# Expert lookup in blocks: the U rows of a token tile first, then its V rows one token at a time

**Trace summary.** The page is one execution under the profiler, slowest core; times in us unless marked ns, Lnnn a source line. Parts: engine busy times, 40 slices in busy tenths (PEclk is TensorE's granted clock), DMA queues, the critical chain, the costliest instruction groups (busy, mean ns, idle before and its releaser), DMA issues.

```text
span 2587.8 us, 26580 instructions
## 1 busy us (share of the span) xinstructions
PE 2109.7 (82%) x7116; PEld 1111.9 (43%) x7116; DVE 1259.6 (49%) x2894; ACT 504.9 (20%) x1274; POOL 1301.4 (50%) x1228
## 2 busy tenths in 40 slices
PE   7999997997999999888888787676676666776767
PEld 5864443576888646334334333222222222222223
DVE  2114332252101145675576567567567557557653
ACT  2223222452000012121121211212112112111112
POOL 0003221000000016677777777777777777777775
PEclk9999998988999999899999999999999999999999
DMA  6213222105222028899999999999999999999998
GB/s 199 66 49 103 82 83 93 66 1 173 73 73 74 19 68 320 300 375 371 374 369 378 379 345 381 379 348 354 360 358 339 363 335 343 371 360 343 392 374 335
DMA packets 264701, 657.67 MB, mean 254 GB/s; under 512 B 27479, under 2 KB 116504, under 8 KB 264607
## 3 DMA queue, kind: packets, MB, share of 16 engines
q0 software_dynamic: 160768, 572.60, 59.1%
q1 hardware_dynamic: 103847, 83.97, 10.9%
HBM read 652.48 MB, written 4.18 MB: 254 GB/s over the span
## 4 chain that ended last, share of the span: by engine, by line
PE 42%; DMA 23%; issue 15%; POOL 10%; DVE 6%; ACT 1%; DVEq 1%; POOLq 1%; SPq 0%; ACTq 0%
PE bank L555 23%; DMA arena<-in_peer_v_dram,arena 19%; POOL arena L511 10%; PE bank L1024 10%; DMA arena<-in_peer_u_dram,arena 3%; PE bank L551 3%; PE bank L716 2%; PE bank L736 2%; DVE arena L1674 2%; DVEq L1621 1%; PE bank L717 1%; PE bank L878 1%; PE bank L802 1%; PE bank L822 0%; ACT arena L1054 0%
## 5 line engine op out<-in xcount | busy, mean ns | idle before, releaser
L1024 PE MATMUL bank<-arena 128*128 128x512 f32 x2176 | 1072.3, 623 | 391.8 <-DMA arena<-in_peer_v_dram,arena 351.3
L511 POOL DMA_INDIRECT arena<-in_peer_u_dram,arena x544 | 621.3, 1142 | 765.9 <-DVE arena L1661 581.4
L1674 DVE CUSTOM_DVE_ANT_0 arena<-arena 128x1024 f32<-128x1024 f32 x544 | 651.2, 1224 | 475.6 <-DMA arena<-in_peer_u_dram,arena 470.0
L1024 PEld LDWEIGHTS bank<-arena 128*128 128x128 f32 x2176 | 385.2, 193 | 1064.1 <-issue 909.6
L555 PE MATMUL bank<-arena 128*128 128x272 f32 (+8 forms) x2844 | 684.0, 399 | 29.5 <-DMA arena<-in_w_x_out_dram 11.1
L511 POOL DMA_INDIRECT arena<-in_peer_v_dram,arena x544 | 609.5, 1120 | 169.7 <-issue 130.4
L555 PEld LDWEIGHTS bank<-arena 128*128 128x128 f32 (+1 forms) x2844 | 513.7, 190 | 188.7 <-issue 75.3
L1054 ACT ACTIVATE arena<-bank 128x512 f32<-128x512 f32 (+16 forms) x315 | 139.9, 465 | 752.6 <-PE bank L555 428.4
L505 POOL DMA_DIRECT2D arena<-in_cache_k_rope_dram x128 | 69.0, 539 | 332.3 <-issue 332.3
L1305 ACT ACTIVATE arena<-arena 128x128 f32<-128x128 f32 x544 | 162.6, 387 | 14.0 <-DVE arena L1682 14.0
L551 PE MATMUL bank<-arena 128*128 128x128 f32 (+5 forms) x1048 | 130.8, 263 | 41.0 <-DVE arena L1405 10.5
(11 more groups left out here) (138 smaller groups left out, 1009.7 us busy)
## 6 DMA issues: line engine op xcount, KB each, us to landing
arena<-in_cache_kv_latent_dram SPq DMA_DIRECT2D x128, 128.0 KB, 2.0
arena<-in_w_in_dram SPq DMA_DIRECT2D x24, 512.0 KB, 5.9
arena<-in_w_peer_q_dram SPq DMA_DIRECT2D x20, 512.0 KB, 10.4
arena<-in_peer_u_dram,arena POOLq DMA_INDIRECT x544, 6.3
arena<-in_peer_v_dram,arena POOLq DMA_INDIRECT x544, 6.3
arena<-in_w_in_dram SPq DMA_DIRECT2D x6, 1024.0 KB, 6.7
arena<-in_cache_mem_k_dram SPq DMA_DIRECT2D x8, 512.0 KB, 4.2
arena<-in_cache_mem_v_dram SPq DMA_DIRECT2D x8, 512.0 KB, 5.6
```

The source lines that it names most:

```text
L511: pool.indirect_dma_start(out=ring[:, k % RING], out_offset=None, in_=table[0], in_offset=IndirectOffsetOnAxis(ap=ix, axis=0)).then_inc(la ...
L1024: last = pe.matmul(bank[:, 2 * b + c], diag[:, k], vring[:, k % RING, c * 512:(c + 1) * 512], start=(k == 0), stop=(k == 15))
L1674: dve.tensor_tensor_reduce(uring[:, k % RING], uring[:, k % RING], h[:], 1.0, 0.0, ALU.mult, ALU.add, act_a[:, k:k + 1]).then_inc(u_free, 1)
```

**Starting point.**

- time, median of 3: 2582.07 us
- profiled execution's span: 2587.8 us
- TensorE matmul busy: 2109.7 us (82%)
- VectorE busy: 1259.6 us (49%)
- ScalarE busy: 504.9 us (20%)
- GpSimd busy: 1301.4 us (50%)
- indirect and other software DMA: 572.60 MB, 59.1% of 16 engines' span
- moved by all queues: 657.67 MB, mean 254 GB/s

**Task.**

```python
v1, i1 = lax.top_k(s1, 16)          # 128 keys, per token and head
v2, i2 = lax.top_k(s2, 16)
cand = v1[..., :, None] + v2[..., None, :]
sc, sel = lax.top_k(cand, 16)       # 256 sums
idx = ...                           # (N, 128) expert numbers, i1*128 + i2 at sel
gate = jax.nn.softmax(sc, axis=-1)  # (N, 128)
...
a = gelu(einsum('cd,ckd->ck', hc, peer_u[ic]))
out = einsum('ck,ckd->cd', gc * a, peer_v[ic])
```

**Change tried.** The lookup goes tile by tile. For tile p all 128 U gathers come in one block, then all 128 V gathers. The U gathers are as before (one expert column, a row per token). A V gather now brings the 128 experts' rows of one token, so the expert numbers (`idT`) and the weights are transposed. For the product the stationary operand has 32 columns, of which only one is not zero (`zw`, the weights of token n in column n modulo 32), and goes to one of four column groups; each adds to its 32 partitions of PSUM. The diagonals of ScalarE are gone. One ring of 14 serves both kinds of gather. The loops are unrolled. The queries and scores of tile 0 are computed first, for all 16 key sets, and those of the other 416 tokens afterwards, so that 32 instead of 20 loads of `w_peer_q` are made. The sample tokens are the last tile, 32 U and 32 V gathers.

```diff
-RING = 8
-VCRED = 16 - RING
+RING = 14
+QUADS = P // 4
+def gather_order():
+    out = [("u", 0, k) for k in range(P)]
+    for p in range(TILES - 1):
+        out += [("v", p, n) for n in range(P)]
+        out += [("u", p + 1, k) for k in range(P if p < TILES - 2 else NS)]
+    return out + [("v", TILES - 1, n) for n in range(NS)]
...
 # GpSimd
-                for k in range(16):
-                    pool.wait_ge(u_free, it * 32 + (16 + k + 1))
-                    gather(uring, u_in, k, peer_u, idA[:, 16 + k:17 + k])
-                    pool.wait_ge(v_free, it * 32 + (k + 1 + VCRED))
-                    gather(vring, v_in, k, peer_v, idA[:, k:k + 1])
+            for s, (kind, p, n) in enumerate(ORDER):
+                if s == 8:
+                    pool.wait_ge(wo_ev, 2 * TILES)
+                    pool.memset(zw[:], 0.0).then_inc(z_zero, 1)
+                if s >= RING:
+                    was, pp, pn = ORDER[s - RING]
+                    if was == "u":
+                        pool.wait_ge(u_free, u_count(pp, pn))
+                    else:
+                        pool.wait_ge(v_free, v_quads(pp, pn))
+                if kind == "u":
+                    if n % 32 == 0:
+                        pool.wait_ge(id_next, 4 * p + n // 32 + 1)
+                    gather(s, peer_u, idU[:, p % 2, n:n + 1])
+                else:
+                    if n == 0:
+                        pool.wait_ge(idt_ev, p + 1)
+                    t = (n % 4) * (32 if p < TILES - 1 else 8) + n // 4
+                    gather(s, peer_v, idT[:, p % 2, t:t + 1])
...
 # TensorE
-                    for c in range(2):
-                        last = pe.matmul(bank[:, 2 * b + c], diag[:, k], vring[:, k % RING, c * 512:(c + 1) * 512],
-                                         start=(k == 0), stop=(k == 15))
-                    last.then_inc(v_free, 1)
+                for i in range(quads):
+                    at_slot = [PLACE["v", p, 4 * i + j] for j in range(4)]
+                    for s in at_slot:
+                        pe.wait_ge(land[s % RING], land0[s % RING] + 16 * (s // RING + 1))
+                    for c in range(2):
+                        for j in range(4):
+                            last = pe.matmul(bank[32 * j:32 * j + 32, 2 * (p % 2) + c], zw[:, 32 * j + i],
+                                             ring[at_slot[j] % RING][:, c * 512:(c + 1) * 512],
+                                             start=(i == 0), stop=(i == quads - 1))
+                    last.then_inc(v_free, 1)
...
 # ScalarE
-                for k in range(16):
-                    act.wait_ge(v_free, it * 32 + (16 * b + k + 1))
-                    act.activation(diag[:, k], ident[:, 1 if last_step else 0], ACT.Copy,
-                                   scale=wts[:, k:k + 1]).then_inc(diag_done, 1)
+                act.wait_ge(wt_mm, p + 1)
+                dst = zw.rearrange("p (j i) c -> p j (i c)", j=4)[:, :, 0:33 * w - 32:33]
+                src = bank[:, 5, 0:P] if p < TILES - 1 else blockT[:]
+                copy(dst, src.rearrange("p (j i) -> p j i", j=4)).then_inc(z_done, 1)
...
 # VectorE
+            for p in range(TILES - 1):
+                for q in range(4):
+                    pick(4 * p + q + 1)
+                    if p == 0 and q == 3:
+                        products(0, 96, 108)
+                        ids_out(0)
+                        products(0, 108, P)
+                    elif p >= 1 and p < TILES - 1 and q == 2:
+                        products(p, 64, 92)
+                        products(p, 92, 96)
+                    elif p >= 1 and q == 3:
+                        products(p, 96, 104)
+                        ids_out(p)
+                        products(p, 104, P)
+                    elif p >= 2 and q == 0:
+                        products(p, 0, 8)
+                        add_sum(p - 2)
+                        products(p, 8, 24)
+                        final_out(p - 2)
+                        products(p, 24, 32)
+                    else:
+                        products(p, 32 * q, 32 * q + 32)
+                weights(p)
```

More of the change, by code:

```diff
@@ L36 @@
 EH, NKEY, TOPK = 8, 128, 16
-ITS = 17
-RING = 8
-VCRED = 16 - RING
[L41 to L44, removed]
+RING = 14
+QUADS = P // 4
+QJ = 2 * EH
+REST = NT - P
 KV_UNITS = XH // 2 + H + SEQ // P
@@ L92, with u_count, v_quads, pcols @@
 ATT += [("mem", q, h, MEM) for q in range(4) for h in range(XH)]
+def gather_order():
[4 more added lines that the diff above has]
+    return out + [("v", TILES - 1, n) for n in range(NS)]
+ORDER = gather_order()
+PLACE = {entry: s for s, entry in enumerate(ORDER)}
+def u_count(p, k):
+    return P * p + k + 1
+def v_quads(p, n):
+    return QUADS * p + n // 4 + 1
+def pcols(p):
+    return slice(P * p, P * p + (NS if p == TILES - 1 else P))
 def att_groups():
@@ L240, in hybrid_step @@
         keys = at(50.25, [2, P])
[L241 to L246, removed]
+        ring = [at(61 + 4 * i, [D]) for i in range(8)] + [at(133 + 4 * i, [D]) for i in range(RING - 8)]
+        zw = at(93, [P, NS])
+        sc_0 = at(157, [QJ, NKEY])
+        sc_r = at(109, [3, QJ, NKEY])
+        sc_s = at(165, [4, NKEY])
+        hs = at(20, [D])
+        idU = at(1, [2, P], U32)
+        idF = at(54.5, [2, P])
+        idT = at(55.5, [2, P], U32)
+        gates = at(4.75, [2, P])
+        act_a = at(18, [2, P])
+        act_g = at(2, [P])
+        wts = at(2.5, [P])
+        blockT = at(3.0, [NS])
         cand = at(56.5, [2, 256])
@@ L460, in _ @@
             wq = w_peer_q[0].rearrange("(k p) h (a c) -> p k (h a) c", p=P, a=2)
[L461 to L465, removed]
-            sp.dma_start(gfin[:], final_norm.rearrange("(a d) -> a d", a=1).to_broadcast([P, D])).then_inc(ld_gain, 16)
[L468 to L474, removed]
+            for i in range(2 * QJ):
+                if i >= 3:
+                    sp.wait_ge(pq_mm, i - 2)
+                sp.dma_start(wpq[i % 3], wq[:, :, i % QJ]).then_inc(ld_pq[i % 3], 16)
+            sp.wait_ge(pq_mm, 2 * QJ)
+            sp.dma_start(gfin[:], final_norm.rearrange("(a d) -> a d", a=1).to_broadcast([P, D])).then_inc(ld_gain, 16)
+            sp.wait_ge(hs_zero, 1)
+            sp.wait_ge(wo_ev, 2 * TILES)
+            for j in range(4):
+                sp.dma_start(hs[32 * j:32 * j + 8], hall[8 * j:8 * j + 8, TILES - 1]).then_inc(ld_hs, 16)
+            for p in range(TILES - 1):
+                sp.wait_ge(f_out, p + 1)
+                sp.dma_start(y_p[0, p * P:(p + 1) * P], hn[:, p]).then_inc(st_y, 16)
+            sp.wait_ge(f_out, TILES)
+            ys = y_s.rearrange("b t d -> (b t) d")
+            for j in range(4):
+                sp.dma_start(ys[8 * j:8 * j + 8], hn[32 * j:32 * j + 8, TILES - 1]).then_inc(st_y, 16)
+            sp.wait_ge(st_y, 16 * (TILES + 3))
             sp.wait_ge(st_pool, 16 * (NB + 1))
@@ L540, in _, with gather @@
[L540 to L544, removed]
+                            land[s], 16)
+            def gather(s, table, ix):
+                pool.indirect_dma_start(out=ring[s % RING], out_offset=None, in_=table[0],
+                                        in_offset=IndirectOffsetOnAxis(ap=ix, axis=0)).then_inc(land[s % RING], 16)
+            for s, (kind, p, n) in enumerate(ORDER):
[17 more added lines that the diff above has]
+                    gather(s, peer_v, idT[:, p % 2, t:t + 1])
@@ L959, in turn_h, with first_queries, first_scores @@
                 pe.wait_ge(h_norm, i + 1)
+            def turn_h(i):
+                r = rows((i + 1) % TILES)
+                pe.wait_ge(h_norm, i + 1)
                 for c in range(2):
                     n = 2 * i + c
-                    if n >= 4:
-                        pe.wait_ge(hT_ev, n - 3)
+                    if n >= 2:
+                        pe.wait_ge(hT_ev, n - 1)
                     for k in range(4):
-                        last = turn(bank[:, 4 + n % 4, k * P:k * P + r], hn[0:r, i, (4 * c + k) * P:(4 * c + k + 1) * P], r)
+                        last = turn(bank[:, 4 + n % 2, k * P:k * P + r], hn[0:r, i, (4 * c + k) * P:(4 * c + k + 1) * P], r)
                     last.then_inc(hT_mm, 1)
+            def first_queries(q):
+                pe.wait_ge(hT_ev, 2)
+                if q >= 1:
+                    pe.wait_ge(pq_ev, q)
+                for a in range(4):
+                    j = 4 * q + a
+                    pe.wait_ge(ld_pq[j % 3], 16 * (j // 3 + 1))
+                    sum_k(bank[:, 6, a * P:(a + 1) * P], lambda k: wpq[j % 3][:, k], lambda k: hnT[:, k, pcols(0)],
+                          DK).then_inc(pq_mm, 1)
+            def first_scores(q):
+                pe.wait_ge(key_ev, 1)
+                pe.wait_ge(pq_ev, q + 1)
+                if q >= 1:
+                    pe.wait_ge(sc_ev, q)
+                for a in range(4):
+                    last = pe.matmul(bank[:, 7, a * P:(a + 1) * P], qp[:, q % 2, a * P:(a + 1) * P], keysT[:, a % 2],
```

(221 more changed lines are left out.)

218 lines of the change are left out of this document (64 added, 154 removed).

**Estimate beforehand.** The prediction took DMA to bound the lookup before, and VectorE the U blocks after. Four tiles +60 us, start +30, last tile +15, full rings -20 made +85: 2,665 us, range 2,580 to 2,800.

**Outcome.** Slower: a run takes 5.2% more time than it did.

The kernel after takes 2714.36 us (median of 4 runs, 2706.51 to 2716.31), the one before 2584.32 us on the same chip: a ratio of 1.0515, 95% interval 1.0483 to 1.0546. It is slower by about 130 us, where +85 us was forecast.

What follows compares the result with a forecast made beforehand.

Steps and rivals of the forecast that it cites:

- The forecast of the U block: Lookup, U block: products 147 us plus choices 66 to 88 us, at least 213 us; 15 us for slow ring refill, 228 us.
- the first one, that the DMA engines bound the kernel before: Lookup before: DMA engines busy 0.95 of the time at 349 GB/s, one gather 1.50 us on average, 1.43 us without pauses.
- 1.40 us a gather as the best: Lookup after: time the transfers need per gather, giving 180 us for a U block's 128 gathers.
- 165 us plus 5 us of hand-over: Lookup, V block: 118 gathers at 1.40 us, 165 us, after 5 us for gelu, transpose and spread.
- +30 us were set aside: Start of the lookup: first choice and later first block, with all sixteen queries of tile 0 first, add 30 us.
- 4 x 384: Lookup before: each of four tiles taken as 384 us, from 256 gathers at 1.50 us.
- the 20 us taken off for blocks that begin with a full ring: Lookup after: blocks that start with a full ring were to save 20 us.
- the last tile: End of the lookup: the last short tile and its unhidden tail were to add 15 us.
- the V product would be bound by TensorE: V block: if column groups do not overlap, about 2 us a gather and over 2,900 us in all; taken as unlikely.
- The faster outcome of 2,540 us: Lookup: U block at VectorE's 213 us, V block at GpSimd's 1.25 us a gather; chance of ending faster 0.14.

**Why the prediction was right in direction and 45 us short.**

**What is the main cause.** The kernel after is 130 us slower because VectorE's three or four choices of experts (21 to 22 us each) sit between the 128 products of a U block, and a ring of 14 buffers can't carry them over. A U block holds at least 147 us of products and 63 us of choices and took 232 to 239 us (the first one, with four choices and a wait for its first product, 269 us), while in a V block VectorE stood idle for at least 138 of 162 us. Before, the same 128 gathers took 183 to 192 us, the first ones 212 us. In the profile the U blocks lost 196 us and the V blocks gave back 93 us. With the choices moved into the V block, and blocks and all work kept, the kernel took 2517.9 us, 196 us less than the kernel after and 61 us less than the kernel before, and U blocks 1 to 3 took 165 to 188 us: that shows it.

**The forecast of the U block** (128 products, three or four choices, and 15 us for the slowly refilling ring: 228 us) was right in its mechanism and nearly in size: 232 to 239 us. Making each choice in two pieces of 9 and 13 us, with 16 products between, gave 225 to 227 us and 47 us in all; so the ring's standstill is the smaller part and the sum of VectorE's work the larger one.

**The step that failed is the first one, that the DMA engines bound the kernel before.** The prediction took a DMA busy share of 0.95 at 349 GB/s as near saturation and 1.40 us a gather as the best (its own division gave 1.43 us; no row gives 1.40, nor the 118 gathers that it counted in a V block of 128). In V blocks the same engines moved 399 to 404 GB/s, and a gather took 1.27 us; with the choices moved away, U rows, fetched just as before, came at 408 GB/s. What filled the stage before was GpSimd's issuing: 1230.83 us for 1,088 gathers plus 0.30 us between each two, 1,557 of 1,609 us, 97%. A gather's issue takes 0.94 us and 0.30 us when no product runs on VectorE, 1.24 us together. Before, an issue took 1.13 us on average, stretched by products, in V blocks 0.95 us: that makes 0.18 of the 0.21 us by which a gather got quicker; the rest is less waiting for free buffers. That GpSimd's issuing was the limit before is read from these sums. No run tested it, and the chain of work that ended last in the kernel before goes from 1200 to 2560 us over V rows in flight for 33%, over gaps between instructions for 22%, over GpSimd for 16% and over TensorE's V product for 14%, so the ring of 8 V buffers may have had a part in it.

By this step the V blocks were forecast too long: 165 us plus 5 us of hand-over (gelu, transpose, spread), against 162 to 164 us measured. The hand-over did not show, since the ring took V gathers meanwhile.

**The start was under-sized.** +30 us were set aside for the choice ahead of the first product and the queries of tile 0. Measured, the first product began at 1019.4 us instead of 979.5 us, 40 us later (21 us are the choice; most of the rest are TensorE's queries and scores for two further groups of keys of tile 0, about 9 us each, ahead of the last residual product), and the first U block, which holds U gathers alone, took 58 us more than the first 128 gathers before.

**The errors partly cancelled, and that is luck.** In the profiled executions 117 us came instead of 85. Too low in the forecast were the first U block and the late start (280 us against 228 + 30, 22 us), the three other U blocks (22 us together), the speed of the kernel before (its four tiles took 1521 us, not 4 x 384, which makes 15 us) and the 20 us taken off for blocks that begin with a full ring, a saving that no block shows. Too high were the V blocks (31 us), the last tile (+15 us forecast, +4 us measured) and some 3 us of rounding. The medians lie 13 us further apart than the two profiled executions, which is spread between executions.

**The rivals.** That the V product would be bound by TensorE did not happen: a group of four tokens took 1.92 to 3.7 us in a period of 5.12 us. The faster outcome of 2,540 us needed U blocks at VectorE's 213 us and V blocks at GpSimd's 1.25 us a gather; the second half came true within 2% (1.27 us), the first did not (232 us and more), and the late start was not in that sum.

**An expectation that fell in between.** Putting U and V gathers in turn again, with all else of the change kept, was expected to win 90 us and won nothing (2717.6 us). Spreading VectorE's work does not help when a 21 us choice outlasts a ring of 14 gathers of 1.24 to 1.28 us and the ring is shared in issue order, so that V gathers wait behind U slots for 9 to 12 us. With each choice in two pieces, the same order took 2605.6 us. So both orders pay for the choice, by different ways: in blocks as the sum of work, when alternated as a standstill.

**What is not on the path.** TensorE's granted clock, 0.98 of full speed over the lookup before, read 0.51 (its level of 1.2 GHz) in U blocks 1 and 2, in which TensorE was busy for 8 to 10 of 232 to 239 us, and 0.65 to 0.80 on average in V blocks, in which it was busy for about half of the time; V blocks with 0.65 and 0.77 took 162.2 and 161.8 us.

**What stays open.** The alternated form with split choices is 28 us slower than the kernel before (2605.6 against 2577.7 us). Its trace is 49 us behind at gather 256 and 13 us at the end, so the late start and the first block, which holds U gathers alone, are more than the whole of it; which share the early queries have, no run shows, since none undid them alone. Nor does a run show why U blocks with the same gathers and products took 165 us in one place and 188 us in another once the choices were gone. And with the choices in the V block the first U block still took 263 us.

**What to carry to other kernels.**

Before work is regrouped into blocks, add up for each block what each engine must do in it; an engine that is at 49% over the whole can be the limit of one block and idle in the next, and a ring of n buffers moves only n transfers across the border. Put what may be done at any time (here the next tile's choices) into the block in which its engine is idle. And before calling a stage bound by DMA, add the issuing engine's busy time to the gaps between issues: here 1.13 + 0.30 us a gather filled 97% of the stage, while the DMA engines at a busy share of 0.96 still had room.

**What the runs showed of the hardware.**

- GpSimd's indirect gather is held by a running VectorE product with two operands in SBUF: it takes 0.94 us alone and 1.99 us when products of 1.15 us follow each other without a gap, one issue per two products (a period of 2.29 us). When products come at the pace of the gathers it can cost nearly nothing: with the choices in the V block, one U block ran at 1.29 us a gather with VectorE busy for 148 of 165 us and an issue at 0.99 us on average; another, with the same gathers and products, ran at 1.47 us a gather. By the Trainium skill, "SBUF — State Buffer", "SBUF: two separate sides", the port pair that the two engines share is an exclusive lock, not a division of bandwidth. The trace agrees in that an issue that begins beside a running product is not slowed in proportion, but ends about one product (1.05 us) later. The same page, "Who interferes with whom", says that a VectorE instruction with two SBUF inputs contends with a GpSimd instruction that reads SBUF, but also that `tensor_tensor` was not seen to stall a DMA; the operation here is the product with a sum over the row, the gather reads its row numbers from SBUF, and the issue is stalled.
- Gathers of 4 KB rows, one row for each of 128 partitions, reach 409 GB/s on one core with 14 buffers, at a DMA busy share of 1.03; before, the share read 0.96 at 359 GB/s. So 0.96 did not mean that nothing was left. Whether still faster issuing would win more is not shown: a V gather took 9.5 us from issue to landing (median) in the kernel after, against 6.3 us before.
- Four column groups of 32 with 128 rows take 1.92 us for eight 128 x 32 x 512 float32 products at the best, 0.24 us each, and up to 3.7 us in other groups; one 128 x 128 x 512 product took 0.99 us before (1072.3 us for 1,088).
